# Feed-forward input projection with the weights stationary and the tokens moving

## The chip, the cores and the metric

One Trainium2 chip, of which the kernel uses one core. The metric is device time in microseconds of one execution. Before the change, three timed executions took 2396.38, 2400.95 and 2400.76 us, median 2400.76 us.

## The reference

Two pre-norm residual layers over 256 tokens of width 2048, batch 1, all in float32. Layer 0 mixes with block-sparse and differential attention, layer 1 with a sliding-window attention; each layer ends with a dense gated feed-forward part of hidden width 5632. Shift, scale and gate vectors (six a layer) come from a conditioning vector through a projection of its own, `cond @ ada_w`. The part that the change touches is:

```python
def swiglu(h, w_in, w_out):
    gate, up = jnp.split(h @ w_in, 2, axis=-1)     # 256 x 2048 @ 2048 x 11264
    return (jax.nn.silu(gate) * up) @ w_out        # 256 x 5632 @ 5632 x 2048

for layer in range(2):
    ...                                            # attention, residual add
    h = rms_norm(x) * (1.0 + sc2) + sh2
    x = x + g2 * swiglu(h, ffn_w_in[layer], ffn_w_out[layer])
```

## The kernel before, in words

**Number format.** Every projection is a product of float32 operands, done in the rounded type fp32r with the rounding error carried along: each operand is split into a rounded part `hi` and a rest `lo = value - hi`, and three matmuls, hi*hi, hi*lo and lo*hi, are summed in PSUM. ScalarE makes the `hi` of the weights (function `hi`, L431), VectorE the `lo` (function `lo`, L677).

**Weights.** They stream from HBM once. SyncE issues DMAs of 1 MB, a "quad" (512 rows by 512 columns), into a ring `raw` of four places. A quad is two "pairs" of 256 rows; a pair is two k-tiles of 128 rows. `w_hi` and `w_lo` hold four pairs each. ScalarE waits until TensorE has given a pair buffer back (`pair_used`), VectorE until ScalarE is done (`hi_ready`), TensorE until VectorE is done (`lo_ready`). These waits, with the instruction order written out on each engine, set the order of all work; there is no planner.

**A projection before the change.** In `pair` (L1155 to L1168) the activations are stationary and the weights move. For each of two k-tiles and each of two halves of the tokens (128 each), three matmuls are issued, L1164 to L1166, with a stationary block of 128 features x 128 tokens and 512 moving weight columns: 12 matmuls a pair. The output is token-major, 128 tokens x 512 columns, in one PSUM bank for each half of the tokens. All projections of the kernel use this function.

**The feed-forward input projection.** The hidden width is cut into 22 blocks of 256 a layer. The 512 weight columns of a block are 256 gate columns followed by their 256 up columns. A block takes eight pairs (2048 rows). Two blocks alternate between two slots of two PSUM banks (b = 0, 1), so one is summed while the other is drained. The hidden width is also cut into three splits of 16, 16 and 12 k-tiles (`SPLITS`); each split runs its blocks of the input projection (`fin`) and then its part of the output projection (`fout`), whose results are added to `x`.

**Draining a block.** While TensorE works on the next block, the last one goes through these steps, put by position between the pairs of that next block: ScalarE behind its conversion of pair 3 does SiLU of the gate half (`silu_step`); VectorE behind its pair 3 multiplies with the up half into `hid`, token-major (`gated`); TensorE behind pair 2 of the next block transposes `hid` in four 128x128 pieces into bank 4 or 5 (`hid_transposes`, each a call of `tr` at L1153); ScalarE behind pair 5 rounds the transposed block into `hT_hi` (`hidden_hi`, L593); VectorE behind its pair 5 makes the rest `hT_lo` (`hidden_lo`, L1012). `hT_hi` and `hT_lo` are the stationary operands of the output projection; TensorE waits for the last of them before the last pair of the first output block (`before_out`). The last block of a split is drained in the same way beside the first block of `fout`.

**Beside it.** In the input projections of layer 0, and in the first split of layer 1, VectorE also does steps of the conditioning projection (L699), whose weights come over the same SyncE queue. 22 blocks a layer, 44 in all, go through the changed code.

Of the kernel before, what the change touches and what calls it, by code (L numbers as in the profile page):

```python
# [165 lines left out]
def kernel_program(nc, T):  # L166
# [30 lines left out]
    with ExitStack() as ctx:  # L197
# [61 lines left out]

        silu = work[:, 0:1024].rearrange("p (b t n) -> p b t n", b=2, t=TT)  # L260
        hid = work[:, 1024:2048].rearrange("p (b t n) -> p b t n", b=2, t=TT)
        upd = work[:, 2048:3072].rearrange("p (t n) -> p t n", t=TT)
# [38 lines left out]
        silu_done = sem("silu_done")  # L301
        hidT_done = sem("hidT_done")
        hTh_done = sem("hT_hi_done")
# [86 lines left out]
        @block.gpsimd  # L390
        def _(pool):
            pool.sem_inc(lo_ready, LO_CREDIT)
            pool.sem_inc(pair_used, USED_CREDIT)
            pool.sem_inc(ada_step, ADA_CREDIT)
            pool.sem_inc(acc_free, ACC_CREDIT)
            pool.sem_inc(evacuated, EVAC_CREDIT)
            pool.sem_inc(hidT_done, HT_CREDIT)
            pool.sem_inc(hTl_done, HT_CREDIT)
            pool.memset(ones[:, :], 1.0).then_inc(s_setup, 2)
            for dst, name in ((ident[:, :], "ident"), (rope_ab[:, :, :, :], "rope_ab"), (rope_c[:, :, :, :], "rope_c"),  # L400
                              (ada_bias[:, :, :, :], "ada_bias"), (work[:, 0:256], "masks")):
                pool.dma_start(dst, T[name]).then_inc(s_const, 16)
            for dst, name in ((subln[:, :], "subln"), (sinks[:, :], "sinks"), (work[:, 256:768], "lam")):
                pool.dma_start(dst, T[name].partition_broadcast(P)).then_inc(s_const, 16)


            for c in range(5):

                if c == 0:
                    pool.wait_ge(xT_done, 12)  # L410
                else:
                    pool.wait_ge(evacuated, EVAC_CREDIT + C_KV.block0 + c)
                pool.dma_start(bias_c, T["swa_b_in"][c].partition_broadcast(P)).then_inc(bias_landed, 16)
            pool.wait_ge(yT_done, 12)
            for n in range(NB):
                pool.wait_ge(evacuated, C_OUT0.block0 + n + 1)
                pool.dma_start(bias_o[:, n % 2, :],
                               T["swa_b_out"][n].partition_broadcast(P)).then_inc(bo_landed[n % 2], 16)
            pool.wait_ge(evacuated, EVAC_CREDIT + chain[-1].block0 + 4)
            pool.dma_start(gate[:, :], T["final_norm"].partition_broadcast(P)).then_inc(final_landed, 16)  # L420
# [3 lines left out]
        def _(act):  # L424
# [155 lines left out]
            def ffn(layer):  # L580
                h0 = 22 * layer

                def silu_step(ph, h0, j, b):
                    blk = ph.block0 + j
                    act.wait_ge(pair_used, USED_CREDIT + 2 * ph.quad0 + 8 * (j + 1))
                    act.wait_ge(evacuated, blk + 1)
                    nc.scalar.activation(silu[:, b, :, :],
                                         bank(2 * b, 2).rearrange("p (t n) -> p t n", t=TT)[:, :, 0:HB],
                                         ACT.Silu).then_inc(silu_done, 1)

                def hidden_hi(h0, j, b):
                    act.wait_ge(hidT_done, HT_CREDIT + h0 + j + 1)
                    nc.scalar.activation(hT_hi[:, ds(2 * j, 2), :], bank(4 + b).rearrange("p (k s) -> p k s", k=2),  # L593
                                         ACT.Copy).then_inc(hTh_done, 1)
                for s, (fin, fout) in enumerate(FFN[layer]):
                    def body(i, first=False):
                        for b in range(2):
                            for p in range(8):
# [6 lines left out]
                                if p == 5:  # L605
                                    hidden_hi(h0, 2 * i + b - 1, 1 - b)
                    body(0, True)
                    repeat(act, 1, fin.n, body)

                    def out_body(i, first=False):  # L610
                        for b in range(2):
                            for p in range(fout.pairs):
                                hi(fout, i, b * fout.pairs + p)
                                if first and b == 0:
                                    if p == 3:
                                        silu_step(fin, h0, 2 * fin.n - 1, 1)
                                    if p == 5:
                                        hidden_hi(h0, 2 * fin.n - 1, 1)
                                elif s == 2 and p == 5:
# [50 lines left out]
        def _(dve):  # L670
# [330 lines left out]
            def ffn(layer):  # L1001
                h0 = 22 * layer

                def gated(ph, h0, j, b):
                    dve.wait_ge(silu_done, h0 + j + 1)
                    dve.wait_ge(hidT_done, h0 + j + 1)
                    tt(hid[:, b, :, :], bank(2 * b, 2).rearrange("p (t n) -> p t n", t=TT)[:, :, HB:2 * HB],
                       silu[:, b, :, :], ALU.mult).then_inc(evacuated, 1)

                def hidden_lo(h0, j, b):  # L1010
                    dve.wait_ge(hTh_done, h0 + j + 1)
                    tt(hT_lo[:, ds(2 * j, 2), :], bank(4 + b).rearrange("p (k s) -> p k s", k=2),  # L1012
                       hT_hi[:, ds(2 * j, 2), :].bitcast(F32), ALU.subtract).then_inc(hTl_done, 1)
# [135 lines left out]
        def _(pe):  # L1149
# [5 lines left out]
            def pair(ph, i, b, p, slot, hi, lo, q=None):  # L1155
# [3 lines left out]
                for k in range(2):  # L1159
                    kt = 2 * p + k  # L1160
                    for t in range(TT):
# [4 lines left out]
                        last = mm(out, lo[:, kt, tok], w_hi[:, q % PAIRS, k, :], start=False,  # L1166
                                  stop=(kt == 2 * ph.pairs - 1))
                last.then_inc(pair_used, 1)  # L1168

# [173 lines left out]

            def blocks(ph, hi, lo, slot=0, x_at=None, before=None, behind=None):


                def body(i, first=False):
                    for b in range(ph.blocks):
                        pe.wait_ge(evacuated, ph.block(i, b) + 1)
                        for p in range(ph.pairs):  # L1350
# [3 lines left out]
                            if before:  # L1354
                                before(i, b, p, first)
                            pair(ph, i, b, p, (slot + b) % 2, hi, lo)
                            if behind:
# [4 lines left out]
            def ffn(layer, n_norm):  # L1362
                h0 = 22 * layer
                for s, (fin, fout) in enumerate(FFN[layer]):
                    summed_in, summed_out = FFN_SUMS[layer][s]

                    def hid_transposes(j, b):
                        pe.wait_ge(evacuated, EVAC_CREDIT + fin.block0 + j + 1)
                        pe.wait_ge(hTl_done, h0 + j + 1)
                        for k in range(2):  # L1370
                            for t in range(TT):
                                last = tr(ps[:, (4 + b) * 512 + k * SEQ + t * P:(4 + b) * 512 + k * SEQ + (t + 1) * P],
                                          hid[:, b, t, k * P:(k + 1) * P])
                        last.then_inc(hidT_done, 1)

                    def behind_in(i, b, p, first):
                        if p == 2 and not (first and b == 0):
                            hid_transposes(2 * i + b - 1, 1 - b)
                        if first and summed_in and (b, p) in ((0, 4), (1, 3)):
# [6 lines left out]
                    def behind_out(i, b, p, first):  # L1386
                        if first and b == 0:
                            if p == 2:
                                hid_transposes(2 * fin.n - 1, 1)
                            if summed_out and p in (0, 3):  # L1390
                                sums(summed_out, p // 3)
                            if s == 0 and p == fout.pairs - 1:
                                spread_gate(1 + 2 * layer, G2[layer], G2[layer])
                    blocks(fin, xT_hi, xT_lo, x_at=n_norm if s == 0 else None, behind=behind_in)
                    blocks(fout, hT_hi, hT_lo, before=before_out, behind=behind_out)
# [150 lines left out]
```

## Time and profile before

| | |
|---|---|
| median of three timed executions | 2400.76 us (2396.38 to 2400.95) |
| span of the profiled execution | 2402.0 us; the profile gives no time around its span |
| mean granted TensorE clock | 0.982 of full |
| TensorE matmuls | 2210.0 us busy (92%), 10348 |
| TensorE weight loads | 1841.0 us busy (77%), 10348 |
| VectorE | 1744.0 us busy (73%) |
| ScalarE | 955.6 us busy (40%) |
| HBM | 246 GB/s over the span |

The profile is of one execution. PE is TensorE's matmuls, PEld its weight loads, which overlap them; DVE is VectorE, ACT ScalarE. `L1164` is a line of the kernel. A matmul's recorded end is modelled and runs into the next one, so the time that a matmul takes of the engine is read from start to start, not from its duration. `128*128` is the stationary block, `128x512 f32` the output. Where a wait has several causes, the one that came last is named. "issue" is time in which an engine waited for nothing that the profile shows.

### The profile page before, as it was taken

What the parts mean: (1) busy time and instruction counts of PE and PEld (TensorE: products, weight loads), DVE (VectorE), ACT (ScalarE), POOL (GpSimd) and SP (SyncE); (2) the same over time, 40 slices, a digit from 0 to 9 for tenths busy, and PEclk for the clock granted to TensorE, in tenths of its full rate; (3) what the DMA queues carried; (4) which work ended last, traced back from release to release, by engine and by line L of the source; (5) the groups of instructions that cost most, each with busy time, mean ns of one, the idle gap of its engine ahead of it and who ended that gap; (6) DMA issues with size and microseconds to landing.
All of it is one profiled execution on the core that took longest, in us unless ns stands there. A gap on an engine that the chain in (4) does not pass through costs nothing.

```text
span 2402.0 us, 27802 instructions
## 1 busy us (share of the span) xinstructions
PE 2210.0 (92%) x10348; PEld 1841.0 (77%) x10348; DVE 1744.0 (73%) x2089; ACT 955.6 (40%) x1236; POOL 10.1 (0%) x23
## 2 busy tenths in 40 slices
PE   0199999989999999999998999898999999999997
PEld 0178888778888788887886788787888788887886
DVE  6898889898779877898777856498775545554454
ACT  1054444435443344433444344244443344433443
POOL 0000000000000000000000000000000000000000
PEclk9999999999999999999999999899999999999999
DMA  8876776786768877788766632285774455554533
GB/s 334 348 302 271 286 278 245 296 333 250 277 264 330 342 281 287 267 357 314 286 244 250 236 122 99 97 330 220 281 280 174 177 178 190 192 193 175 189 150 151
DMA packets 82438, 593.12 MB, mean 247 GB/s; under 512 B 9409, under 2 KB 9441, under 8 KB 10785
## 3 DMA queue, kind: packets, MB, share of 16 engines
q1 hardware_dynamic: 81056, 587.25, 63.8%
q0 software_dynamic: 1280, 4.51, 0.7%
q8 instruction: 66, 1.08, 0.2%
q14 instruction: 36, 0.29, 0.0%
HBM read 589.62 MB, written 2.10 MB: 246 GB/s over the span
## 4 chain that ended last, share of the span: by engine, by line
PE 43%; issue 36%; DVE 13%; DMA 4%; DVEq 2%; ACT 2%; SPq 0%; POOL 0%; ACTq 0%; POOLq 0%
PE ps L1164 12%; PE ps L1166 12%; PE ps L1165 12%; DVE acc L699 6%; DMA ada_raw<-in_ada 4%; DVE w_lo L677 3%; PE ps L1153 2%; DVE work L970 1%; DVE x L973 1%; DVEq L971 1%; PE ps L1231 1%; PE ps L1236 1%; PE ps L1234 1%; PE ps L1250 0%; PE ps L1248 0%
## 5 line engine op out<-in xcount | busy, mean ns | idle before, releaser
L431 ACT ACTIVATE w_hi<-raw 128x1024 fp32r<-128x1024 f32 x728 | 767.9, 1061 | 1087.8 <-PE ps L1166 989.2
L677 DVE TENSOR_TENSOR w_lo<-raw,w_hi 128x1024 fp32r<-128x1024 f32 x728 | 887.9, 1222 | 427.5 <-ACT w_hi L431 424.4
L1164 PE MATMUL ps<-w_hi,xT_hi 128*128 128x512 f32 x1952 | 773.8, 396 | 31.3 <-DVE w_lo L677 22.5
L1166 PE MATMUL ps<-w_hi,xT_lo 128*128 128x512 f32 x1952 | 765.4, 392 | 0.0
L1165 PE MATMUL ps<-w_lo,xT_hi 128*128 128x512 f32 x1952 | 764.8, 392 | 0.0
L699 DVE SCALAR_TENSOR_TENSOR acc<-ada_raw,cond,acc 128x512 f32<-128x512 f32 (+1 forms) x656 | 485.8, 747 | 19.6 <-DMA ada_raw<-in_ada 12.4
L1164 PEld LDWEIGHTS ps<-w_hi,xT_hi 128*128 128x128 f32 x1952 | 369.7, 189 | 110.4 <-issue 31.9
L1166 PEld LDWEIGHTS ps<-w_hi,xT_lo 128*128 128x128 f32 x1952 | 369.3, 189 | 78.5
L1165 PEld LDWEIGHTS ps<-w_lo,xT_hi 128*128 128x128 f32 x1952 | 369.8, 189 | 74.7
L1164 PE MATMUL ps<-w_hi,hT_hi 128*128 128x512 f32 x960 | 377.3, 393 | 5.0 <-DVE w_lo L677 2.9
L1166 PE MATMUL ps<-w_hi,hT_lo 128*128 128x512 f32 x960 | 374.3, 390 | 0.0
L1165 PE MATMUL ps<-w_lo,hT_hi 128*128 128x512 f32 x960 | 374.1, 390 | 0.0
L1164 PEld LDWEIGHTS ps<-w_hi,hT_hi 128*128 128x128 f32 x960 | 180.6, 188 | 43.8 <-DVE w_lo L677 4.6
L1166 PEld LDWEIGHTS ps<-w_hi,hT_lo 128*128 128x128 f32 x960 | 180.5, 188 | 38.1
L1165 PEld LDWEIGHTS ps<-w_lo,hT_hi 128*128 128x128 f32 x960 | 180.6, 188 | 36.6
L1153 PE MATMUL ps<-ident,work 128*128 128x128 f32 x448 | 70.2, 303 | 47.1 <-ACT work L535 26.0
L1153 PEld LDWEIGHTS ps<-ident,work 128*128 128x128 f32 x448 | 62.0, 160 | 56.3 <-ACT work L535 26.4
L1153 PE MATMUL ps<-ident,acc 128*128 128x128 f32 x192 | 27.5, 297 | 82.4 <-DVE acc L699 82.4
L1153 PEld LDWEIGHTS ps<-ident,acc 128*128 128x128 f32 x192 | 25.0, 154 | 85.0 <-issue 64.2
L1012 DVE TENSOR_TENSOR hT_lo<-ps,hT_hi 128x512 f32 (+1 forms) x44 | 30.4, 692 | 71.2 <-ACT hT_hi L593 71.0
L593 ACT ACTIVATE hT_hi<-ps 128x512 f32 (+1 forms) x44 | 26.3, 598 | 96.4 <-PE ps L1153 96.4
L970 DVE TENSOR_TENSOR work<-ps,gate 128x1024 f32<-128x1024 f32 x28 | 34.1, 1219 | 30.0 <-PE ps L1166 29.8
(145 smaller groups left out, 931.9 us busy)
## 6 DMA issues: line engine op xcount, KB each, us to landing
ada_raw<-in_ada SPq DMA_DIRECT2D x176, 1024.0 KB, 6.6
raw<-in_ffn_in SPq DMA_DIRECT2D x176, 1024.0 KB, 4.8
raw<-in_ffn_out SPq DMA_DIRECT2D x88, 1024.0 KB, 6.3
raw<-in_ab_in SPq DMA_DIRECT2D x48, 1024.0 KB, 7.2
raw<-in_swa_in SPq DMA_DIRECT2D x20, 1024.0 KB, 5.4
raw<-in_ada SPq DMA_DIRECT2D x16, 1024.0 KB, 10.6
raw<-in_ab_out SPq DMA_DIRECT2D x16, 1024.0 KB, 7.0
raw<-in_swa_out SPq DMA_DIRECT2D x16, 1024.0 KB, 7.2
```

What stands on the lines that cost most here:

```text
L431: nc.scalar.activation(w_hi[:, p % PAIRS, :, :], raw[:, t % RAW, 2 * (p % 2):2 * (p % 2) + 2, :], ACT.Copy).then_inc(hi_ready, 1)
L593: nc.scalar.activation(hT_hi[:, ds(2 * j, 2), :], bank(4 + b).rearrange("p (k s) -> p k s", k=2), ACT.Copy).then_inc(hTh_done, 1)
L677: tt(w_lo[:, p % PAIRS, :, :], raw[:, (p // 2) % RAW, 2 * (p % 2):2 * (p % 2) + 2, :], w_hi[:, p % PAIRS, :, :].bitcast(F32), ALU.subtract ...
L699: stt(out=dst, in0=src, scalar=cond[:, kt:kt + 1], in1=dst, op0=ALU.mult, op1=ALU.add).then_inc(ada_step, 1)
L970: tt(upd, src, gate[:, ds(j * NT, NT)].unsqueeze(1).broadcast_to([P, TT, NT]), ALU.mult)
L971: dve.drain()
L973: tt(xs, xs, upd, ALU.add).then_inc(evacuated, 1)
L1012: tt(hT_lo[:, ds(2 * j, 2), :], bank(4 + b).rearrange("p (k s) -> p k s", k=2), hT_hi[:, ds(2 * j, 2), :].bitcast(F32), ALU.subtract).then ...
L1153: return nc.tensor.transpose(out, in_, ident[:, :])
L1164: mm(out, hi[:, kt, tok], w_hi[:, q % PAIRS, k, :], start=(kt == 0), stop=False)
L1165: mm(out, hi[:, kt, tok], w_lo[:, q % PAIRS, k, :], start=False, stop=False)
L1166: last = mm(out, lo[:, kt, tok], w_hi[:, q % PAIRS, k, :], start=False, stop=(kt == 2 * ph.pairs - 1))
```

## The change

The input projection of the feed-forward part gets a function of its own, `columns_pair`. In it the weights are stationary, in blocks of 128 rows x 128 columns, and the 256 tokens move. For each of two k-tiles and each of four groups of 128 weight columns it issues three matmuls with 256 moving columns: 24 a pair. The output is feature-major: 128 hidden features on the partitions, 256 tokens along a bank. Groups 0 and 1 (gate) fill the two halves of the slot's first bank, groups 2 and 3 (up) those of the second. The first matmul into a bank opens it for both halves (`start` only for even c).

`hid` thereby comes out feature-major, as the output projection wants it. The transposes go, with the semaphore `hidT_done`; `hidden_hi` reads `hid` in SBUF after waiting for the product (`evacuated`), and `hidden_lo` reads `hid` too. `gated` waits, before it overwrites `hid`, for the rounding of two blocks ago (`hTh_done`, which now starts with a credit of two). Places and order of the steps on ScalarE and VectorE stay as they were. The other projections keep `pair`.

```diff
@@ -257,8 +257,8 @@
         kT_c = acc[:, 4:8, :].rearrange("p a n -> p (a n)").rearrange("p (g s) -> p g s", g=8)
         v_c = ada_raw[:, 1, 0, :].rearrange("p (t n) -> p t n", t=TT)
 
-        silu = work[:, 0:1024].rearrange("p (b t n) -> p b t n", b=2, t=TT)
-        hid = work[:, 1024:2048].rearrange("p (b t n) -> p b t n", b=2, t=TT)
+        silu = work[:, 0:1024].rearrange("p (b k s) -> p b k s", b=2, k=2)
+        hid = work[:, 1024:2048].rearrange("p (b k s) -> p b k s", b=2, k=2)
         upd = work[:, 2048:3072].rearrange("p (t n) -> p t n", t=TT)
         bias_o = work[:, 3072:4096].rearrange("p (b n) -> p b n", b=2)
         xn = work[:, :].rearrange("p (t n) -> p t n", t=TT)
@@ -299,7 +299,6 @@
         xl_done = sem("xT_lo_done")
 
         silu_done = sem("silu_done")
-        hidT_done = sem("hidT_done")
         hTh_done = sem("hT_hi_done")
         hTl_done = sem("hT_lo_done")
 
@@ -394,7 +393,7 @@
             pool.sem_inc(ada_step, ADA_CREDIT)
             pool.sem_inc(acc_free, ACC_CREDIT)
             pool.sem_inc(evacuated, EVAC_CREDIT)
-            pool.sem_inc(hidT_done, HT_CREDIT)
+            pool.sem_inc(hTh_done, HT_CREDIT)
             pool.sem_inc(hTl_done, HT_CREDIT)
             pool.memset(ones[:, :], 1.0).then_inc(s_setup, 2)
             for dst, name in ((ident[:, :], "ident"), (rope_ab[:, :, :, :], "rope_ab"), (rope_c[:, :, :, :], "rope_c"),
@@ -584,14 +583,12 @@
                     blk = ph.block0 + j
                     act.wait_ge(pair_used, USED_CREDIT + 2 * ph.quad0 + 8 * (j + 1))
                     act.wait_ge(evacuated, blk + 1)
-                    nc.scalar.activation(silu[:, b, :, :],
-                                         bank(2 * b, 2).rearrange("p (t n) -> p t n", t=TT)[:, :, 0:HB],
+                    nc.scalar.activation(silu[:, b, :, :], bank(2 * b).rearrange("p (k s) -> p k s", k=2),
                                          ACT.Silu).then_inc(silu_done, 1)
 
-                def hidden_hi(h0, j, b):
-                    act.wait_ge(hidT_done, HT_CREDIT + h0 + j + 1)
-                    nc.scalar.activation(hT_hi[:, ds(2 * j, 2), :], bank(4 + b).rearrange("p (k s) -> p k s", k=2),
-                                         ACT.Copy).then_inc(hTh_done, 1)
+                def hidden_hi(ph, j, b):
+                    act.wait_ge(evacuated, EVAC_CREDIT + ph.block0 + j + 1)
+                    nc.scalar.activation(hT_hi[:, ds(2 * j, 2), :], hid[:, b, :, :], ACT.Copy).then_inc(hTh_done, 1)
                 for s, (fin, fout) in enumerate(FFN[layer]):
                     def body(i, first=False):
                         for b in range(2):
@@ -603,7 +600,7 @@
                                 if p == 3:
                                     silu_step(fin, h0, 2 * i + b - 1, 1 - b)
                                 if p == 5:
-                                    hidden_hi(h0, 2 * i + b - 1, 1 - b)
+                                    hidden_hi(fin, 2 * i + b - 1, 1 - b)
                     body(0, True)
                     repeat(act, 1, fin.n, body)
 
@@ -615,7 +612,7 @@
                                     if p == 3:
                                         silu_step(fin, h0, 2 * fin.n - 1, 1)
                                     if p == 5:
-                                        hidden_hi(h0, 2 * fin.n - 1, 1)
+                                        hidden_hi(fin, 2 * fin.n - 1, 1)
                                 elif s == 2 and p == 5:
                                     square(2 * i + b - 1, EVAC_CREDIT + fout.block0 + 2 * i + b)
                     out_body(0, True)
@@ -1003,13 +1000,13 @@
 
                 def gated(ph, h0, j, b):
                     dve.wait_ge(silu_done, h0 + j + 1)
-                    dve.wait_ge(hidT_done, h0 + j + 1)
-                    tt(hid[:, b, :, :], bank(2 * b, 2).rearrange("p (t n) -> p t n", t=TT)[:, :, HB:2 * HB],
+                    dve.wait_ge(hTh_done, h0 + j + 1)
+                    tt(hid[:, b, :, :], bank(2 * b + 1).rearrange("p (k s) -> p k s", k=2),
                        silu[:, b, :, :], ALU.mult).then_inc(evacuated, 1)
 
                 def hidden_lo(h0, j, b):
-                    dve.wait_ge(hTh_done, h0 + j + 1)
-                    tt(hT_lo[:, ds(2 * j, 2), :], bank(4 + b).rearrange("p (k s) -> p k s", k=2),
+                    dve.wait_ge(hTh_done, HT_CREDIT + h0 + j + 1)
+                    tt(hT_lo[:, ds(2 * j, 2), :], hid[:, b, :, :],
                        hT_hi[:, ds(2 * j, 2), :].bitcast(F32), ALU.subtract).then_inc(hTl_done, 1)
                 for s, (fin, fout) in enumerate(FFN[layer]):
                     summed_in, summed_out = FFN_SUMS[layer][s]
@@ -1167,6 +1164,22 @@
                                   stop=(kt == 2 * ph.pairs - 1))
                 last.then_inc(pair_used, 1)
 
+            def columns_pair(ph, i, b, p, slot, hi, lo):
+
+                q = b * ph.pairs + p
+                pe.wait_ge(lo_ready, LO_CREDIT + ph.pair(i, q) + 1)
+                for k in range(2):
+                    kt = 2 * p + k
+                    for c in range(4):
+                        out = bank(2 * slot + c // 2)[:, (c % 2) * SEQ:(c % 2 + 1) * SEQ]
+                        wh = w_hi[:, q % PAIRS, k, c * P:(c + 1) * P]
+                        wl = w_lo[:, q % PAIRS, k, c * P:(c + 1) * P]
+                        mm(out, wh, hi[:, kt, :], start=(kt == 0 and c % 2 == 0), stop=False, skip_group_check=True)
+                        mm(out, wh, lo[:, kt, :], start=False, stop=False, skip_group_check=True)
+                        last = mm(out, wl, hi[:, kt, :], start=False, stop=(kt == 2 * ph.pairs - 1),
+                                  skip_group_check=True)
+                last.then_inc(pair_used, 1)
+
             def sums(n, h, b=6, steps=None, read=None):
 
 
@@ -1341,7 +1354,7 @@
                     sums(SH2[0], n // 19)
             norm(1, SC2[0])
 
-            def blocks(ph, hi, lo, slot=0, x_at=None, before=None, behind=None):
+            def blocks(ph, hi, lo, slot=0, x_at=None, before=None, behind=None, product=pair):
 
 
                 def body(i, first=False):
@@ -1353,7 +1366,7 @@
                                 pe.wait_ge(xl_done, 4 * x_at + max(p // 2, slot) + 1)
                             if before:
                                 before(i, b, p, first)
-                            pair(ph, i, b, p, (slot + b) % 2, hi, lo)
+                            product(ph, i, b, p, (slot + b) % 2, hi, lo)
                             if behind:
                                 behind(i, b, p, first)
                 body(0, True)
@@ -1364,18 +1377,7 @@
                 for s, (fin, fout) in enumerate(FFN[layer]):
                     summed_in, summed_out = FFN_SUMS[layer][s]
 
-                    def hid_transposes(j, b):
-                        pe.wait_ge(evacuated, EVAC_CREDIT + fin.block0 + j + 1)
-                        pe.wait_ge(hTl_done, h0 + j + 1)
-                        for k in range(2):
-                            for t in range(TT):
-                                last = tr(ps[:, (4 + b) * 512 + k * SEQ + t * P:(4 + b) * 512 + k * SEQ + (t + 1) * P],
-                                          hid[:, b, t, k * P:(k + 1) * P])
-                        last.then_inc(hidT_done, 1)
-
                     def behind_in(i, b, p, first):
-                        if p == 2 and not (first and b == 0):
-                            hid_transposes(2 * i + b - 1, 1 - b)
                         if first and summed_in and (b, p) in ((0, 4), (1, 3)):
                             sums(summed_in, b)
 
@@ -1385,13 +1387,11 @@
 
                     def behind_out(i, b, p, first):
                         if first and b == 0:
-                            if p == 2:
-                                hid_transposes(2 * fin.n - 1, 1)
                             if summed_out and p in (0, 3):
                                 sums(summed_out, p // 3)
                             if s == 0 and p == fout.pairs - 1:
                                 spread_gate(1 + 2 * layer, G2[layer], G2[layer])
-                    blocks(fin, xT_hi, xT_lo, x_at=n_norm if s == 0 else None, behind=behind_in)
+                    blocks(fin, xT_hi, xT_lo, x_at=n_norm if s == 0 else None, behind=behind_in, product=columns_pair)
                     blocks(fout, hT_hi, hT_lo, before=before_out, behind=behind_out)
                     pe.wait_ge(gate_copied, 2 + 2 * layer)
                     h0 += 2 * fin.n
```

## Rows read from the trace of the kernel before

**Rows 1.** Page, part 1: busy time, share of the span, instructions of each engine.
```profile
PE 2210.0 (92%) x10348; PEld 1841.0 (77%) x10348; DVE 1744.0 (73%) x2089; ACT 955.6 (40%) x1236; POOL 10.1 (0%) x23
```

**Rows 2.** Page, part 4: chain that ended last, shares of the span by line.
```profile
PE ps L1164 12%; PE ps L1166 12%; PE ps L1165 12%; DVE acc L699 6%; DMA ada_raw<-in_ada 4%; DVE w_lo L677 3%; PE ps L1153 2%; DVE work L970 1%; DVE x L973 1%; DVEq L971 1%; PE ps L1231 1%; PE ps L1236 1%; PE ps L1234 1%; PE ps L1250 0%; PE ps L1248 0%
```

**Rows 3.** Stretch of six blocks: length; PE, PEld, DVE, ACT, POOL busy; clock, DMA share, GB/s.
```profile
1669.00:1803.00 134.00, 134.00 (x607) 110.91 (x605) 96.56 (x108) 56.77 (x60) 0.00 (x0) 1.00 0.74 278
```

**Rows 4.** Waits: who waited for whom; us in total, times, longest.
```profile
ACT w_hi L431 <- PE ps L1166: 989.2, 588, 8.3
...
PE ps L1164 <- DVE w_lo L677: 25.4, 13, 3.8
```

**Rows 5.** Timeline of TensorE: start us, us, engine, line, operation, count.
```profile
1669.12 0.60 PE L1153 MATMUL ps<-ident,work 128*128 128x128 f32 x4
...
1779.66 0.39 PE L1164 MATMUL ps<-w_hi,xT_hi 128*128 128x512 f32 x1
...
1780.11 0.39 PE L1166 MATMUL ps<-w_hi,xT_lo 128*128 128x512 f32 x1
...
1781.01 0.40 PE L1165 MATMUL ps<-w_lo,xT_hi 128*128 128x512 f32 x1
...
1781.48 0.40 PE L1164 MATMUL ps<-w_hi,xT_hi 128*128 128x512 f32 x1
...
1784.46 0.39 PE L1165 MATMUL ps<-w_lo,xT_hi 128*128 128x512 f32 x1
...
1791.94 0.39 PE L1165 MATMUL ps<-w_lo,xT_hi 128*128 128x512 f32 x1
...
1802.60 0.60 PE L1153 MATMUL ps<-ident,work 128*128 128x128 f32 x4
```

**Rows 6.** Page, part 5, rounding steps: count, busy us, mean ns, idle before and releaser.
```profile
L1012 DVE TENSOR_TENSOR hT_lo<-ps,hT_hi 128x512 f32 (+1 forms) x44 | 30.4, 692 | 71.2 <-ACT hT_hi L593 71.0
L593 ACT ACTIVATE hT_hi<-ps 128x512 f32 (+1 forms) x44 | 26.3, 598 | 96.4 <-PE ps L1153 96.4
```

**Rows 7.** Timeline of TensorE's weight loads, two neighbours.
```profile
1779.43 0.19 PEld L1164 LDWEIGHTS ps<-w_hi,xT_hi 128*128 128x128 f32 x1
1779.66 0.19 PEld L1165 LDWEIGHTS ps<-w_lo,xT_hi 128*128 128x128 f32 x1
```

**Rows 8.** Timeline of TensorE at the lower clock, after a pause.
```profile
1914.57 0.63 PE L1166 MATMUL ps<-w_hi,xT_lo 128*128 128x512 f32 x1
...
1918.41 0.63 PE L1166 MATMUL ps<-w_hi,xT_lo 128*128 128x512 f32 x1
```

**Rows 9.** Stretch of rows 8, columns as in rows 3.
```profile
1914.00:1918.50 4.50, 4.50 (x12) 3.44 (x12) 2.84 (x3) 0.00 (x0) 0.00 (x0) 0.50 0.57 211
```

**Rows 10.** Timeline of TensorE: attention outputs with 64 moving columns, float32.
```profile
1528.84 0.39 PE L1251 MATMUL ps<-ada_raw,gate 128*128 128x64 f32 x2
...
1530.18 0.39 PE L1251 MATMUL ps<-ada_raw,gate 128*128 128x64 f32 x2
```

**Rows 11.** Groups by form: weight loads, and steps that read SBUF (columns of rows 6).
```profile
L1164 PEld LDWEIGHTS ps<-w_hi,xT_hi 128*128 128x128 f32 x1952 | 369.7, 189 | 110.4 <-issue 31.9 <-DVE work L1071 4.3
...
L439 ACT ACTIVATE xT_lo<-x 128x512 fp32r<-128x512 f32 x40 | 24.7, 618 | 34.8 <-DVE x L973 34.6
...
L800 DVE TENSOR_TENSOR work<-work,gate 128x512 f32<-128x512 f32 x24 | 16.6, 693 | 1.8
...
L1250 PEld LDWEIGHTS ps<-ada_raw,gate 128*128 128x128 f32 x32 | 4.9, 192 | 0.0
```

**Rows 12.** Timeline of TensorE: attention outputs with 256 moving columns, float32.
```profile
376.33 1.02 PE L1248 MATMUL ps<-work,gate 128*128 128x256 f32 x4
...
378.48 0.59 PE L1251 MATMUL ps<-work,gate 128*128 128x256 f32 x2
```

**Rows 13.** Timeline of all engines: VectorE's product and ScalarE's next conversion but one.
```profile
1796.87 0.68 DVE L1007 TENSOR_TENSOR work<-ps,work 128x512 f32<-128x512 f32 x1
...
1800.07 1.06 ACT L431 ACTIVATE w_hi<-raw 128x1024 fp32r<-128x1024 f32 x1 [1.66 <-PE ps L1166]
```

## Prediction

> **What bounds the kernel now.** I read the page's busy shares first. TensorE's matmul row is busy 92% of the 2402.0 us span, its weight-load row 77%, VectorE 73%, ScalarE 40% [rows 1]. Busy shares are an average over stages, so I went to the chain that ended last: its three largest items are the three matmul lines of the projections, L1164 to L1166, at 12% each [rows 2]. Then to the changed stage alone. In a stretch of six blocks of the feed-forward input projection TensorE is busy all 134.00 of 134.00 us at the full granted clock, VectorE 96.56, ScalarE 56.77, the DMA engines 74% [rows 3]. The waits say the same from the other side: ScalarE waits 989.2 us for TensorE to give back a weight buffer, TensorE only 25.4 us for a converted weight [rows 4]. So in this stage nothing but TensorE sets the pace, and the change is worth what it does to TensorE's time per block.
>
> That time can be read off the timeline. Matmuls start every 0.2267 us: from 1784.46 to 1791.94 are 33 steps, 7.48/33 [rows 5]. A block is 8 weight pairs of 12 matmuls, 96 x 0.2267 = 21.76 us, and the four transposes of the hidden block lie among them. From the transposes at 1669.12 to those at 1802.60 are six blocks, 133.48/6 = 22.25 us each [rows 5]. So the transposes cost 22.25 - 21.76 = 0.49 us a block: 0.45 directly (1780.11 to 1781.01 is 0.90 us where two steps would be 0.453), the rest in a dozen matmuls behind them that come 0.23 to 0.24 us apart. There are 44 blocks, as the copies of the transposed block count [rows 6], so 352 pairs. The stage is 44 x 22.25 = 979 us of the span.
>
> **The change part by part.** (1) Removed: 44 x 4 transposes, 44 x 0.49 = 21.6 us of TensorE. None of it lies beside other work of TensorE, and it paces the stage, so all of it counts.
>
> (2) Put in place of 96 matmuls of 512 moving columns in a block: 192 of 256. The columns are the same, 49,152 a block. Each matmul has its own load of a 128x128 stationary block; before, two neighbours with the same stationary block were loaded twice as well [rows 7], so the loads double to 192. No row shows a 256-column matmul of this number type, so I bound its period p.
>
> What the streaming alone takes: at half clock the same 512-column matmuls start every 0.4267 us (1914.57 to 1918.41, nine steps) [rows 8], with a granted clock of 0.50, the lower of the two levels (1.2 GHz) [rows 9]. Half of that is 0.2133, so at full clock 0.0134 us of each 0.2267 is surplus that the clock alone does not explain, about 13 ns. 256 columns then stream in 0.1067.
> What a weight load takes: attention matmuls with only 64 moving columns start every 0.1117 us (1528.84 to 1530.18, twelve instructions) [rows 10], though 64 columns need less than that. They wait for their weight load, and load records are as long there as here (192 and 189 ns) [rows 11].
> A load starts with the matmul ahead of it (the load of 1779.66 beside the matmul of 1779.66 [rows 5, 7]), so load and streaming run side by side, and p is the longer of the two plus a surplus.
> Lower end: p = 0.1117, the load's period, no other surplus. Upper end: the pitch of up to 0.235 behind the transposes (1781.01 to 1781.48 [rows 5]) taken as a surplus of 0.0217 for every matmul, p = 0.128. Between them: the surplus falls to half with the columns, p = 0.1133; it stays per matmul, p = 0.1067 + 0.0134 = 0.1201.
> I take 0.1201. The surplus is absent at half clock, so it is not a share of the streaming that would scale with the clock. It looks like a start-up step of each matmul that half clock hides. It is not the 256 columns as such, either: full-precision passes of 256 columns, which stream at half the column rate, start every 0.2150 (376.33 to 378.48, ten instructions) [rows 12], only 2 ns over 0.2133. A step that is 2 there and 13 here, and varies to 21 after a disturbance, looks like fetching at the start of a matmul, which comes once per instruction.
> A block then takes 192 x 0.1201 = 23.06 us against 22.25: +0.81, over 44 blocks +35.6 us. Break-even is 22.25/192 = 0.1159.
>
> The Trainium skill (TensorE: Matmul & The Clock Gate, "Wait — 56ns, not 53.3ns?") has a fixed cost of some 2.5 ns per matmul that shows at 2.4 GHz only. The trace agrees that the surplus is gone at half clock and that full-precision passes pay about 2 ns, but not on the size here: 13 ns. By the page's figure a 256-column matmul would stream in 0.109 and the load's 0.1117 would decide; that result is rival B.
>
> (3) SiLU, product and rounding. SiLU and the product read one bank each instead of halves of two, with the same 512 elements a partition. The two rounding steps read the hidden block in SBUF instead of PSUM; they are 598 and 692 ns now [rows 6]. Steps of the same size that read SBUF are 618 ns on ScalarE and 693 on VectorE [rows 11], so I cost the change of source at nothing, within 0.1 us a step either way. They lie beside TensorE's 22 us. If that cover were gone they would cost 1.3 us a block.
>
> (4) The moved wait. ScalarE's rounding step now waits for VectorE's product instead of the transposes. Behind it on ScalarE stands the next weight conversion, behind that VectorE's, behind that TensorE, with four pair buffers between. The product is done at 1797.55, before ScalarE takes the conversion of 1800.07 that stands ahead of the rounding [rows 13], so the wait is met when it is reached. Before, ScalarE stood 96.4 us waiting for the transposes [rows 6], some 2.2 a block; that goes. It gains nothing by itself, since ScalarE then waits for TensorE instead. VectorE's order is the same. No DMA is moved, and SP's and POOL's queues keep their order; a longer block lowers the DMA rate, 278 GB/s by [rows 3], and does not raise it.
>
> (5) End of the stage. The first output block must have the last hidden block rounded before its last pair. It no longer stands behind transposes and comes earlier than now, so I cost this at nothing.
>
> Sum: -21.6 for transposes, 44 x (192 x 0.1201 - 21.76) = +57.2 for the matmuls, +35.6 together. The profiled execution's span is 2402.0; what lies around the span in that execution is not shown, and the median of the timed runs is 1.2 below it at 2400.76. 2400.8 + 35.6 = 2436 us.
>
> **Rivals.** A, the other side: the surplus goes with the columns, because it is a limit on how fast the moving operand is read. p = 0.1133 (0.2267/2), still over the load's 0.1117. A block takes 21.76 us, the transposes are won whole: -21.6 us, 2379. It decides from p under 0.1159. For it: 0.2267 is a round 17/16 of the streaming time. Against: the surplus is not a constant share of anything else shown, and rises behind a disturbance.
> B: no surplus at 256 columns; the load decides, 0.1117. A block is 21.45: 44 x -0.80 = -35 us, 2366. For it the full-precision rows at 2 ns; against it the 13 here.
> C: streaming and load, now nearly equal (0.107 and 0.112), leave no slack, and the surplus comes on top of the longer: p = 0.1117 + 0.0134 = 0.125, up to 0.128. A block takes 24.0 to 24.6: +77 to +103 us, 2478 to 2503. For it: the periods behind the transposes, where loads are bunched. Against: that the 64-column rows show load-bound matmuls without such a surplus.
> D: the loads are not hidden at all. The Trainium skill says, in the same page's part on packing small matmuls ("The mechanism"), that a load overlaps a running matmul only when it aims at other rows of the array. The trace does not agree: loads of the whole array start with the matmul ahead. As a mechanism of this kernel, p would be 0.1067 + 0.1117 = 0.218, a block 41.9 us and the run some 865 us longer.
> Code supply is no rival of weight: the 64-column rows pass load and matmul each 0.056 us, and 0.060 is needed.
>
> **How the numbers follow.** The forecast (p from 0.1188 to 0.122, 2425 to 2452) has 0.50, A 0.23, B 0.07, C 0.16, D 0.01, and 0.03 is left for periods around break-even. About 0.2% (4.8 us) is what a measurement of this kernel can tell from no change: that is p from 0.1153 to 0.1165. Faster is A and B, 0.30; the same 0.03; slower the forecast, C and D, 0.67. The range holds the forecast, A, and C's near end: 2374 to 2482.
>
> **What would show it.** In the profile after: 256-column matmuls of the changed stage starting every 0.120 us (0.113 for A, 0.112 for B, 0.125 or more for C); no transposes of the hidden block; blocks 23.06 us apart; ScalarE's 96.4 us of waits for transposes gone; the other stages as long as before. The prediction is wrong if the period is under 0.116, or if TensorE waits in this stage for converted weights or for the hidden block, which it does not do now.

## The result and the profile after

The changed kernel takes 2429.06 us (median of four executions, 2426.42 to 2431.75) against 2398.82 us for the kernel before in the same comparison (2396.38 to 2400.95): a ratio of 1.0128, 95% interval 1.0114 to 1.0143, so 27 to 34 us slower. The forecast was 2436 us and +35.6 us. The profiled spans are 2402.0 and 2429.6 us, 27.6 us apart. A span is some 2 us shorter than the time of its execution. The profiled execution of the kernel before was a long one: of twenty other executions of it, whose spans are 2391.1 to 2403.4 us, one was longer. So the medians say more on the size of the loss than the two spans do.

The page of the changed kernel, part 1, answers to [rows 1]:

```profile
PE 2243.2 (92%) x14396; PEld 2046.2 (84%) x14396; DVE 1744.8 (72%) x2089; ACT 956.8 (39%) x1236; POOL 10.1 (0%) x23
```

TensorE has 14396 matmuls where it had 10348. 4224 matmuls of the stage became 8448, and 176 transposes went: 10348 + 4224 - 176 = 14396. VectorE and ScalarE are as busy as before.

TensorE's timeline in the changed stage, columns as in [rows 5]: first at the full granted clock, then at half clock.

```profile
1692.01 0.28 PE L1178 MATMUL ps<-xT_lo,w_hi 128*128 128x256 f32 x1
1692.13 0.28 PE L1179 MATMUL ps<-xT_hi,w_lo 128*128 128x256 f32 x1
...
1693.93 0.28 PE L1179 MATMUL ps<-xT_hi,w_lo 128*128 128x256 f32 x1
...
1932.92 0.41 PE L1177 MATMUL ps<-xT_hi,w_hi 128*128 128x256 f32 x1
...
1933.56 0.41 PE L1177 MATMUL ps<-xT_hi,w_hi 128*128 128x256 f32 x1
```

From 1692.13 to 1693.93 are fifteen steps, 1.80/15 = 0.1200 us; in the forecast it is 0.1201. At half clock three steps take 0.64 us, 0.2133 each, which is 256/512 of the 0.4267 us of [rows 8]. So no surplus shows there, as none did at 512 columns.

Two stretches of the changed kernel, columns as in [rows 3]: one in the middle of the stage, one of the half-clock rows above.

```profile
1690.00:1800.00 110.00, 110.00 (x919) 110.00 (x918) 77.52 (x88) 45.26 (x48) 0.00 (x0) 1.00 0.76 278
...
1933.00:1935.50 2.50, 2.50 (x14) 2.50 (x14) 1.53 (x2) 0.00 (x0) 0.00 (x0) 0.50 0.88 275
```

The weight-load row, which had gaps in [rows 3] (110.91 of 134.00 us), is now busy throughout. VectorE fell from 72% to 70% of the stretch and ScalarE from 42% to 41%: the stage waits for TensorE as before, only longer.

Next ScalarE's rounding of the hidden block, once per block:

```profile
1703.49 0.61 ACT L591 ACTIVATE hT_hi<-work 128x512 f32 x1
1726.53 0.61 ACT L591 ACTIVATE hT_hi<-work 128x512 f32 x1
...
1795.65 0.61 ACT L591 ACTIVATE hT_hi<-work 128x512 f32 x1
```

Four blocks take 92.16 us, 23.04 each, against 22.25 before. No wait stands ahead of these rows. The groups by form say the same of both rounding steps (columns of [rows 6], which they answer):

```profile
L1009 DVE TENSOR_TENSOR hT_lo<-work,hT_hi 128x512 f32 x32 | 21.9, 685 | 0.0
...
L591 ACT ACTIVATE hT_hi<-work 128x512 f32 x32 | 19.7, 615 | 0.0
```

The twelve other blocks show 0.0 as well. The 96.4 us of waits for transposes and the 71.2 us of VectorE behind them are gone, and the kernel is slower: idle time of engines that TensorE paces was worth nothing. Reading SBUF instead of PSUM costs ScalarE 17 ns a step (615 against 598) and saves VectorE 7.

By stages of the two profiles, cut at the first matmul of each (the last output projection of a layer so holds what follows it, up to layer 1's first projection or to the end of the span):

```
stage                                       before    after   difference
six input projections (FFN), together       990.46  1023.43       +33.0
six output projections (FFN), together      547.97   542.93        -5.0
everything else, together                   863.6    863.2         -0.4
```

### The profile page after: what moved, and what is told of

It reads as the page before. It is cut to its first block, busy times and chain, and to the rows that moved or that the text cites. A ratio compares the mean times of both kernels' runs of the same rounds, so it can differ in the third digit from the quotient of the medians.

```text
span 2429.6 us, 35862 instructions
## 1 busy us (share of the span) xinstructions
PE 2243.2 (92%) x14396; PEld 2046.2 (84%) x14396; DVE 1744.8 (72%) x2089; ACT 956.8 (39%) x1236; POOL 10.1 (0%) x23
## 4 chain that ended last, share of the span: by engine, by line
PE 46%; issue 36%; DVE 11%; DMA 4%; DVEq 1%; ACT 1%; SPq 0%; POOL 0%; ACTq 0%; POOLq 0%
PE ps L1177 7%; PE ps L1179 7%; PE ps L1178 7%; PE ps L1161 7%; PE ps L1163 7%; PE ps L1162 7%; DVE acc L696 5%; DMA ada_raw<-in_ada 3%; DVE w_lo L674 2%; PE ps L1150 2%; DVE work L967 1%; PE ps L1249 1%; PE ps L1244 1%; DVEq L968 1%; PE ps L1247 1%
## 5 line engine op out<-in xcount | busy, mean ns | idle before, releaser
L1177 PE MATMUL ps<-xT_hi,w_hi 128*128 128x256 f32 x2816 | 800.5, 284 | 16.2 <-DVE w_lo L674 15.4
L1178 PE MATMUL ps<-xT_lo,w_hi 128*128 128x256 f32 x2816 | 799.6, 284 | 0.0
L1179 PE MATMUL ps<-xT_hi,w_lo 128*128 128x256 f32 x2816 | 799.5, 284 | 0.0
L1177 PEld LDWEIGHTS ps<-xT_hi,w_hi 128*128 128x128 f32 x2816 | 543.4, 193 | 18.2 <-issue 18.2
L1178 PEld LDWEIGHTS ps<-xT_lo,w_hi 128*128 128x128 f32 x2816 | 543.4, 193 | 0.0
L1179 PEld LDWEIGHTS ps<-xT_hi,w_lo 128*128 128x128 f32 x2816 | 543.4, 193 | 0.0
L1161 PE MATMUL ps<-w_hi,xT_hi 128*128 128x512 f32 x544 | 217.2, 399 | 11.9 <-DVE w_lo L674 6.0
L1163 PE MATMUL ps<-w_hi,xT_lo 128*128 128x512 f32 x544 | 213.5, 392 | 0.0
L1162 PE MATMUL ps<-w_lo,xT_hi 128*128 128x512 f32 x544 | 213.0, 392 | 0.0
L1161 PEld LDWEIGHTS ps<-w_hi,xT_hi 128*128 128x128 f32 x544 | 102.8, 189 | 34.6 <-issue 9.8
L1150 PE MATMUL ps<-ident,acc 128*128 128x128 f32 x192 | 27.6, 298 | 81.4 <-DVE acc L696 81.4
```

The lines of the kernel that those rows point to most:

```text
L1150: return nc.tensor.transpose(out, in_, ident[:, :])
L1161: mm(out, hi[:, kt, tok], w_hi[:, q % PAIRS, k, :], start=(kt == 0), stop=False)
L1162: mm(out, hi[:, kt, tok], w_lo[:, q % PAIRS, k, :], start=False, stop=False)
L1177: mm(out, wh, hi[:, kt, :], start=(kt == 0 and c % 2 == 0), stop=False, skip_group_check=True)
L1178: mm(out, wh, lo[:, kt, :], start=False, stop=False, skip_group_check=True)
L1179: last = mm(out, wl, hi[:, kt, :], start=False, stop=(kt == 2 * ph.pairs - 1), skip_group_check=True)
```

## The experiments

**1. The transposes alone.** Theory: TensorE paces the stage, each block's transposes cost it 0.49 us, and 256-column matmuls cost it 0.120 us each. Rival: the transposes were hidden, and the whole loss is the matmuls'. The first run takes the change's drain without its matmuls:

```diff
-                    blocks(fin, ..., behind=behind_in, product=columns_pair)
+                    blocks(fin, ..., behind=behind_in, product=pair)
```

> One half of the change alone: the feed-forward input projection keeps 12 matmuls of 512 columns a pair with the tokens stationary, but the four transposes of the hidden block are gone and the drain reads the hidden block as in the changed kernel (its elements are then not the reference's). Theory (TensorE paces the stage, a transposed block costs it 0.49 us): blocks 21.76 us apart, 38 blocks inside the stage and 6 beside the first output block gain 0.49 us each, 21 us faster than the kernel before, about 2378 us, up to 4 us more where the stage starts. Rival (the transposes are hidden, and the loss of the change is only what the matmuls add): no change, 2399 us.

Measured: 2377.25 us (2374.55 to 2377.45), ratio to the kernel before 0.9909, interval 0.9895 to 0.9922, or 19 to 25 us faster. Its rounding steps of the hidden block:

```profile
1696.23 0.61 ACT L591 ACTIVATE hT_hi<-work 128x512 f32 x1
1717.99 0.61 ACT L591 ACTIVATE hT_hi<-work 128x512 f32 x1
...
1783.27 0.61 ACT L591 ACTIVATE hT_hi<-work 128x512 f32 x1
```

Four blocks in 87.04 us, 21.76 each, as the term said. The rival falls. The good half of the change is worth what was forecast, and the matmuls cost the rest: 2429 - 2377 = 52 us by the medians, 54.4 by the spans (2429.6 - 2375.2).

**2 to 4. The period against the moving columns.** Why does a 256-column matmul take 0.120 us? Theory: streaming at 2.4 GHz plus a fixed 13.3 ns for each matmul, unless the weight load is longer. Rivals: the swapped operands cost it; the surplus comes per column and 0.120 is a floor of the load; or the number type is slow at few columns. In these three kernels the weights are stationary as in the change, but the moving operand is cut from both k-tiles of the pair side by side. The columns moved per pair stay at 6144, but the sums are not the reference's. With 512 columns and 12 matmuls:

```diff
-                for k in range(2):
-                    ...
+                hi2 = hi[:, 2 * p:2 * p + 2, :].rearrange("p k s -> p (k s)")
+                lo2 = lo[:, 2 * p:2 * p + 2, :].rearrange("p k s -> p (k s)")
+                for j in range(12):
+                    k, c, kind = j // 3 % 2, j // 6 % 4, j % 3
+                    at = 512 * (j % 1)
+                    w = (w_lo if kind == 2 else w_hi)[:, q % PAIRS, k, c * P:(c + 1) * P]
+                    x_in = (lo2 if kind == 1 else hi2)[:, at:at + 512]
+                    last = mm(bank(2 * slot + j % 2)[:, 0:512], w, x_in, start=(p == 0 and j < 2), ...)
```

The others have 384 columns and 16 matmuls, and 192 columns (at offsets 0 and 192) and 32 matmuls.

> The changed kernel with its weights stationary, but each matmul of the stage moves 512 columns (both k-tiles of the pair side by side, so the sums are not the reference's), 12 a pair. Theory (13.3 ns of surplus a matmul, whichever operand is stationary): period 0.2267 us, blocks of 21.76 us, about 2375 us. Rival (what costs is that weights are stationary, with fresh buffers as the source of the loads): period 0.240 us, blocks of 23.04 us, as slow as the changed kernel.

> The same with 384 moving columns, 16 matmuls a pair: the columns moved are the same. Theory (a surplus per matmul of 13.3 ns): period 0.160 + 0.0133 = 0.1733 us, blocks of 22.19 us. Rival (the surplus comes per column, and 0.120 us at 256 columns is a floor set by the weight load): 384 x 0.2267/512 = 0.170 us, blocks of 21.76 us.

> The same with 192 moving columns, 32 matmuls a pair. Theory (streaming plus 13.3 ns, or the load's period, whichever is longer): 0.080 + 0.0133 = 0.093 us is under the load's 0.1117 us, so 0.1117 us, blocks of 28.6 us, about 2680 us. Rival (0.120 us at 256 columns is already the floor of the load in this number type): 0.120 us again, blocks of 30.7 us, about 2770 us. Third (the number type streams slower below 256 columns): more than 0.150 us.

Measured, one execution each: 2373.34, 2393.88 and 2675.31 us. TensorE's timeline in the stage, 512 columns:

```profile
1699.89 0.39 PE L1178 MATMUL ps<-xT_hi,w_hi 128*128 128x512 f32 x1
...
1701.93 0.39 PE L1178 MATMUL ps<-xT_hi,w_hi 128*128 128x512 f32 x1
```

384 columns:

```profile
1699.84 0.33 PE L1178 MATMUL ps<-xT_hi,w_lo 128*128 128x384 f32 x1
...
1702.96 0.33 PE L1178 MATMUL ps<-xT_lo,w_hi 128*128 128x384 f32 x1
```

192 columns:

```profile
1779.77 0.28 PE L1178 MATMUL ps<-xT_lo,w_hi 128*128 128x192 f32 x1
...
1782.00 0.28 PE L1178 MATMUL ps<-xT_hi,w_hi 128*128 128x192 f32 x1
```

Nine steps of 0.2267, eighteen of 0.1733 and twenty of 0.1115 us in the mean (at 192 columns single steps are 109 to 117 ns). With the changed kernel's 0.1200 that makes a line:

```
columns   columns/2.4 GHz   period   difference
512       213.3 ns          226.7    13.4
384       160.0 ns          173.3    13.3
256       106.7 ns          120.0    13.3
192        80.0 ns          111.5    31.5   (the load's period of rows 10 is 111.7)
```

The rows of 192 columns at half clock give the load's period there, since 192 columns stream in 0.160 us at 1.2 GHz (the second fence has columns as in [rows 3]):

```profile
2099.12 0.41 PE L1178 MATMUL ps<-xT_hi,w_lo 128*128 128x192 f32 x1
...
2101.04 0.41 PE L1178 MATMUL ps<-xT_hi,w_lo 128*128 128x192 f32 x1
```

```profile
2098.40:2101.40 3.00, 3.00 (x16) 3.00 (x16) 1.92 (x2) 0.00 (x0) 0.00 (x0) 0.50 0.74 251
```

Nine steps of 0.2133 us: what sets the pace of 192 columns, by the table the load, takes about twice as long at half clock as at full clock (0.1115). So the 0.2133 us of a 256-column matmul at half clock is as long as its streaming and as its load.

All three rivals fall. With 512 columns, stationary weights are as fast as stationary tokens. The surplus is the same at 512, 384 and 256 columns, so it comes per matmul. At 192 the load's period decides and it lies under 0.120, so 0.120 was not the load's floor, and no slower streaming at few columns shows. What the runs don't separate is whether the 13.3 ns belong to the start of a matmul or to the change of its stationary block: each of these matmuls has a load of its own.

**5 and 6. Where some of the forecast loss went.** The block's +0.79 us (23.04 - 22.25) makes 34.8 us over 44 blocks; the profiles differ by 27.6. In the kernel before, two matmuls of TensorE start 4.2 us apart at four places, between the output projection of a split and the next input projection, where 0.23 us would do. The changed kernel has the same four stops. The timeline of VectorE and TensorE at the first of them:

```profile
817.44 0.39 PE L1166 MATMUL ps<-w_hi,hT_lo 128*128 128x512 f32 x1
...
817.87 1.23 DVE L970 TENSOR_TENSOR work<-ps,gate 128x1024 f32<-128x1024 f32 x1 [2.06 <-PE ps L1166]
819.16 1.23 DVE L973 TENSOR_TENSOR x<-x,work 128x1024 f32<-128x1024 f32 x1
820.31 1.22 DVE L677 TENSOR_TENSOR w_lo<-raw,w_hi 128x1024 fp32r<-128x1024 f32 x1
...
821.67 0.77 PE L1164 MATMUL ps<-w_hi,xT_hi 128*128 128x512 f32 x1 [3.84 <-DVE w_lo L677]
```

The last matmul of the output projection releases an update of two steps, and only behind it comes the weight rest that TensorE's next matmul needs. The granted clock falls for some microseconds afterwards. The next fence holds the ten microseconds behind each stop, columns as in [rows 3], in the kernel before:

```profile
821.60:831.60 10.00, 9.93 (x33) 7.97 (x34) 8.17 (x10) 2.12 (x2) 0.00 (x0) 0.73 0.94 356
1098.50:1108.50 10.00, 9.97 (x34) 8.04 (x35) 8.36 (x10) 2.12 (x2) 0.00 (x0) 0.75 0.95 359
1913.50:1923.50 10.00, 9.92 (x32) 7.93 (x33) 4.95 (x5) 2.12 (x2) 0.00 (x0) 0.71 0.54 211
2185.30:2195.30 10.00, 9.92 (x37) 8.08 (x38) 5.79 (x5) 2.12 (x2) 0.00 (x0) 0.83 0.53 210
```

and in the changed kernel:

```profile
825.20:835.20 10.00, 9.96 (x71) 10.00 (x72) 8.84 (x11) 2.12 (x2) 0.00 (x0) 0.83 0.93 338
1106.80:1116.80 10.00, 9.94 (x71) 9.97 (x72) 9.06 (x11) 2.12 (x2) 0.00 (x0) 0.84 0.97 360
1931.20:1941.20 10.00, 9.93 (x70) 9.96 (x71) 5.79 (x5) 2.12 (x2) 0.00 (x0) 0.83 0.57 211
2208.20:2218.20 10.00, 9.99 (x71) 10.00 (x72) 5.72 (x5) 2.12 (x2) 0.00 (x0) 0.83 0.57 211
```

The mean clock is 0.73, 0.75, 0.71 and 0.83 before and 0.83 or 0.84 after: the four stretches fall short of full clock by 0.98 x 10 = 9.8 us before and 6.7 after. To test that this is where some of the loss hid, both kernels were run without the stops, by making the next split's first weight rests earlier:

```diff
-                                if not (first and s == 0 and n < AHEAD):
+                                if not (first and n < (3 if s else AHEAD)):
                                     lo(fin, i, n)
...
                     if s < 2:
+                        for n in range(3):
+                            lo(FFN[layer][s + 1][0], 0, n)
                         update(NB - 1, 1, used(NB - 1))
```

> The kernel before, with one thing moved: at the end of each of the four splits that another split follows, VectorE makes the rests of the next three weight pairs ahead of the last update of the residual instead of behind it. The full computation. Theory: the 4.2 us in which TensorE stands between an output and the next input projection, and the half-clock stretch behind it (about 13 matmuls that take 0.2 us more each), go at all four places: 4 x 4.0 + 4 x 2.5 = 26 us, about 2373 us. Rival (TensorE waits there for something else, the instruction supply say): no change, 2399 us.

> The changed kernel with the same move; the full computation. Theory (what the change cost less than forecast, 27.6 us against 35.6 by the profiles, came mostly from shorter half-clock stretches behind these four stops, 1.2 us each): without the stops that part goes, and the distance between this run and the kernel before with the same move is 31 to 34 us by the spans, so about 2406 us. Rival (the missing microseconds lie elsewhere, in the blocks themselves): the distance stays at 27 to 28 us.

Measured: the kernel before with the move 2373.14 us (2372.36 to 2376.05), ratio 0.9897 to the kernel before, interval 0.9879 to 0.9915; the changed kernel with the move 2407.51 us (2406.74 to 2411.05), ratio 1.0039, interval 1.0026 to 1.0053. The first of the four stretches, in the kernel before with the move and then in the changed kernel with it:

```profile
814.60:824.60 10.00, 10.00 (x45) 8.26 (x45) 9.85 (x12) 4.25 (x4) 0.00 (x0) 1.00 1.01 424
```

```profile
821.40:831.40 10.00, 10.00 (x84) 9.96 (x84) 9.85 (x12) 4.23 (x4) 0.00 (x0) 1.00 1.02 422
```

TensorE is busy 10.00 of 10.00 us at the full clock in all eight stretches, and the distance between the two kernels is 34.3 us by the spans (2404.6 - 2370.3) and 34.4 by the medians. The upper end of what was expected was 34, and the rival's 27 to 28 is out. The kernel before with this move is also the fastest that computes everything: 25.6 us faster than before by the medians, where 26 was expected (31.7 by the spans, of which the kernel before has a long one). Without the stops the terms of the input projections close: 44 x 1.28 us for the matmuls, less 38 x 0.49 for the transposes that lie in them, less 1.1 at the two starts shown below, make 36.6 us, and 36.4 was measured.

Of the 6.7 us between the two distances (34.3 and 27.6), the input projections hold 3.4: they differ by 36.4 us together without the stops and by 33.0 with them. The output projections hold 2.5: -2.5 without, -5.0 with. The rest is in stages that the change does not touch. By the medians the two distances are 34.4 and 30.2 us, and the interval of the second, 27 to 34, nearly reaches the first. So that the stops hid part of the loss is likely, but its size, 4 to 7 us, is not shown. Is a shorter half-clock stretch a merit of the change? The run of experiment 1 has the old matmuls and the same stops; its four stretches of ten microseconds:

```profile
814.10:824.10 10.00, 9.97 (x31) 7.99 (x32) 7.79 (x10) 2.12 (x2) 0.00 (x0) 0.69 0.88 329
1088.10:1098.10 10.00, 9.91 (x33) 7.99 (x34) 8.25 (x10) 2.12 (x2) 0.00 (x0) 0.74 0.97 368
1894.80:1904.80 10.00, 9.90 (x37) 8.03 (x38) 5.81 (x5) 2.12 (x2) 0.00 (x0) 0.83 0.55 210
2161.70:2171.70 10.00, 9.96 (x37) 8.17 (x38) 5.75 (x5) 2.12 (x2) 0.00 (x0) 0.83 0.52 210
```

They are 0.69 to 0.83 for the same work, so the stretch varies from stop to stop and run to run. One profile of each kernel does not show that the change shortens it.

## Why the prediction was right

**What bounds the stage: right.** TensorE had no gap in the stretches shown before and after, and 168 us of waits on ScalarE and VectorE (96.4 and 71.2) went without a gain. Only at the starts was the prediction's reading that TensorE does not wait here for converted weights too broad: it did so before the change too, at the four stops and once a layer at the rows shown below.

**The transposes, -21.6 us: right.** Alone they gave 21.4 us by the medians of experiment 1 (2398.73 - 2377.25). By the stages of its profile the feed-forward input projections are 18.9 us shorter and the output projections 4.5; the span's 26.8 holds 3.4 us more from stages that the run does not change.

**The period of a 256-column matmul, 0.1201 us: measured 0.1200.** This was the only operation that the trace before did not show, and everything hung on its sign, since break-even was 0.1159. The choice between a surplus per matmul and one per column was made from two facts, that the surplus vanishes at half clock and that full-precision passes have nearly none. Both fitted the other reading too, as the chance of 0.23 for A said. So the sign of the forecast rested on a choice that no row had settled, and that it came out was in part luck; experiments 2 to 4 show that the surplus is per matmul. The prediction's guess at its cause, fetching at the start of a matmul, is not shown. The upper bound of 0.128, from the uneven matmuls behind transposes, did not come back: in the changed stage 2755 of 2816 steps from the first to the second of three matmuls with one output (L1177 to L1178) are 120 ns.

The Trainium skill's rule of a fixed cost per matmul that shows at 2.4 GHz only (TensorE: Matmul & The Clock Gate, "Wait — 56ns, not 53.3ns?") has the right shape, and its size of 2.5 ns does not hold for this number type: 13.3 ns here, while the float32 passes of [rows 12] pay 2. By the page's figure alone the change would have come out faster.

**The rivals.** A (2379 us) falls by experiment 3: 0.1733 us and not 0.170. B falls with the 0.1200. C falls too: streaming and load lie within 5 ns of each other (106.7 and 111.7) and still no surplus came on top of the longer. D falls: load and streaming run side by side with the load row busy throughout.

**The sum, +35.6 us: 5 too high by the medians (30.2), 8 by the spans (27.6).** The terms of the block hold to 0.02 us (+0.79 for +0.81). What the sum left out is the rest of the run: it took the four half-clock stretches as equal in both kernels, and they were 3 us shorter in the profile after; and the output projections gave back 5.0 us, of which the sum had six blocks' transposes, 2.9; why they gave 2.1 more stays open. Without the stops the measured distance is 34.3 us. Another 1.1 us lies at the starts of the two layers' stages together, here layer 0's before the change:

```profile
556.23 0.39 PE L1166 MATMUL ps<-w_hi,xT_lo 128*128 128x512 f32 x1
...
557.02 0.47 PE L1164 MATMUL ps<-w_hi,xT_hi 128*128 128x512 f32 x1 [0.40 <-DVE w_lo L677]
```

The first matmul of the fifth pair starts 0.79 us behind the one ahead of it, where 0.23 would do, for want of a converted weight. It does so once in each layer, 0.56 us too late each time, and at the slower pace no such step is left: a slower TensorE hides a late VectorE there. With 0.8 us from the block's 0.02 and 0.4 from stages that the change does not touch, these make 7.5 of the 8.0 us by the spans.

**The moved wait and the source of the rounding, at nothing: right.** Neither rounding step waits at all now, and TensorE does not wait for the hidden block.

## What to carry to other kernels

Swapping which operand is stationary leaves the columns alone and changes the number of matmuls. Here each one cost 13.3 ns beside its columns at full clock, so halving the moving width cost 96 x 13.3 ns = 1.28 us a block, more than the 0.49 us of the four transposes that it saved; below about 236 columns (111.7 - 13.3 = 98.4 ns at 2.4 GHz, an estimate from these runs) the weight load's 0.112 us decides and it gets worse fast. Price a new shape from start-to-start periods of the nearest shapes. The two clocks showed here that there is a surplus beside the streaming; they did not show whether it comes per matmul or per column. For that it took periods at several widths. And a whole-run difference mixes the edit with pauses elsewhere: remove the pauses in both kernels before judging a term by the remainder.

## What was not expected of the hardware

The period is a straight line in the columns to within 0.1 ns from 512 to 256, and turns into the load's period without rounding off: 192 columns gave 0.1115 us where streaming and surplus would be 0.0933. At half clock no surplus shows: 512 columns take 0.4267 us, 256 columns 0.2133. Behind the same stop of 4.2 us, TensorE's clock stood at a mean of 0.69 to 0.84 over the next ten microseconds; in the changed kernel the first matmuls behind three of the four stops still ran at full clock, before it fell. At the third of them TensorE starts at 1931.27:

```profile
1931.47 0.28 PE L1178 MATMUL ps<-xT_lo,w_hi 128*128 128x256 f32 x1
...
1932.41 0.28 PE L1177 MATMUL ps<-xT_hi,w_hi 128*128 128x256 f32 x1
...
1932.71 0.41 PE L1179 MATMUL ps<-xT_hi,w_lo 128*128 128x256 f32 x1
```

Eight steps up to 1932.41 take 0.94 us; the steps from 1932.71 on take 0.2133 us each. What decides when the clock falls stays open.
